# The first projection of the second block, taken by halves of the model dimension around the last expert products

### Which function is being tuned?

```python
def first_block(x, ...):                      # attention, gating unit, then a mixture of experts
    h = h + merged @ w_out[l]
    h = h + hier_moe(rms_norm(h, norm2_g[l]), ...)   # 32 experts, top 2 of one group
    return rms_norm(h, norm_f_g)              # a row scale and a gain per column

def hybrid_layer(x, ln1, w_in, ...):          # the second block
    h = rmsnorm(x, ln1)
    z = h @ w_in
    qa, ka, va, qb, kb, vb, fb, qc, kc, vc, ga, gb, gc = jnp.split(z, points, axis=-1)
```

### What does the change do?

Half 0 is the first 512 of the 1024 rows of the `vvf` weights, which meet columns 0 to 511 of `h_tok`. The load queue takes the first half of the gain and half 0 of the `vvf` weights ahead of the second half of the last quad's down weights, and the second gain half and half 1 behind them. The final quad keeps only its left down products and left scatter. `norm(2)` makes the transposes of half 0; then `vvf` takes the high products of tile 0 for half 0, the right down products, two row tiles of the high products of tile 1, the right scatter, the other two, the low products of tile 0, the transposes of half 1, the low products of tile 1, and at last half 1 of both tiles. VectorE makes the low parts of half 0 before it copies the right down products. ScalarE splits half 1 of the weights between its copies for half 0 and half 1, where before this came after all eight copies. `raw_hi` and `raw_lo` are placed in other addresses, in halves.

```diff
--- before.py
+++ after.py
...
@@ -713,6 +717,13 @@
             wo2 = a["w_o_2"][0].rearrange("(k p) n -> p k n", p=P)
             first = {"qi": QI0, "q": Q0, "k": K0, "v": V0, "su": SU0, "sv": SV0, "ga": GA0, "gb": GB0}
 
+            def load_first(half):
+
+                dst = staged3(units_one, WIDTH["vvf"])
+                ks = slice(half * KT // 2, (half + 1) * KT // 2)
+                eng.dma_start(dst[:, ks, 0:256], w_in2[:, ks, VA0:VA0 + 256]).then_inc(first_in[half], 16)
+                eng.dma_start(dst[:, ks, 256:384], w_in2[:, ks, VC0:VC0 + 128]).then_inc(first_in[half], 16)
+
             def load(n):
                 u = units[n]
                 name, i, full = u["name"], u["i"], loaded[u["stage"]]
@@ -726,11 +737,7 @@
                     w = {"wa": wa, "wb": wb, "wo": wo, "wo2": wo2}[name]
                     eng.dma_start(staged3(n), w[:, :, i * UNIT:(i + 1) * UNIT]).then_inc(full, 16)
                 elif name == "vvf":
-                    dst = staged3(n, WIDTH[name])
-                    for half in range(2):
-                        ks = slice(half * KT // 2, (half + 1) * KT // 2)
-                        eng.dma_start(dst[:, ks, 0:256], w_in2[:, ks, VA0:VA0 + 256]).then_inc(first_in[half], 16)
-                        eng.dma_start(dst[:, ks, 256:384], w_in2[:, ks, VC0:VC0 + 128]).then_inc(first_in[half], 16)
+                    load_first(1)
                 elif name == "qbkc":
                     dst = staged3(n, WIDTH[name])
                     eng.dma_start(dst[:, :, 0:256], w_in2[:, :, QB0:QB0 + 256]).then_inc(full, 16)
@@ -838,12 +845,19 @@
                 eng.wait_ge(down_b, QUADS - 2 + it0)
                 load_up(QUADS - 1, 1, 1, last=True)
                 eng.wait_ge(up_full, QUADS - 1 + it0)
-                for half in range(2):
-                    for j in range(QUAD):
-                        cols = slice(half * BANK, (half + 1) * BANK)
-                        e = QUADS * QUAD - QUAD + j
-                        eng.dma_start(expert_down(1, j, True)[:, :, cols], w_down[:, e, :, cols]).then_inc(down_last_in[half], 16)
-
+                load_last(0)
+
+            def load_last(half):
+
+                for j in range(QUAD):
+                    cols = slice(half * BANK, (half + 1) * BANK)
+                    e = QUADS * QUAD - QUAD + j
+                    eng.dma_start(expert_down(1, j, True)[:, :, cols], w_down[:, e, :, cols]).then_inc(down_last_in[half], 16)
+
+            def load_gain(half):
+
+                cols = slice(half * BANK, (half + 1) * BANK)
+                eng.dma_start(wide_g[:, cols], a["norm_f_g"][cols].unsqueeze(0).broadcast_to([P, BANK])).then_inc((normf_in, lnf_in)[half], 16)
 
             for n in range(units_one):
                 if n == STAGES:
@@ -893,6 +907,7 @@
             passes = eng.value_load(npass_i[0:1, 0:1], min_val=1, max_val=S // CAP)
             with eng.If(passes > 1):
                 with eng.Fori(1, passes) as r:
+                    load_last(1)
                     eng.wait_ge(up_a, r * QUADS)
                     load_up(0, 0, 0)
                     load_up(0, 0, 1)
@@ -904,7 +919,11 @@
                     load_up(1, 1, 1, low)
                     load_rest(r * QUADS)
 
-            eng.dma_start(wide_g[:, :], a["norm_f_g"].unsqueeze(0).broadcast_to([P, D])).then_inc(normf_in, 16)
+            load_gain(0)
+            eng.wait_ge(y_b, passes * QUADS)
+            load_first(0)
+            load_last(1)
+            load_gain(1)
 
             for n in range(units_one, len(units)):
                 if n == units_one + STAGES + 1:
@@ -913,10 +932,7 @@
                     for p in range(0, P, COPIES):
                         skewed = bass.AP(bias_rows.tensor, P - 1 - p, [[SKEW - 1, COPIES], [COPIES * SKEW, 12], [1, S]])
                         eng.dma_start(bias2[p:p + COPIES], skewed).then_inc(bias_in, 16)
-                if n == units_one:
-                    eng.wait_ge(y_b, passes * QUADS)
-                    eng.wait_ge(up_full, passes * QUADS)
-                elif n == units_one + 1:
+                if n == units_one + 1:
                     eng.wait_ge(up_a, passes * QUADS)
                 elif n > units_one + STAGES:
                     wait_split(eng, n - STAGES)
...
@@ -1110,24 +1125,22 @@
                 elif kind in ("wo", "wo2"):
                     last = by_tokens(bank, 0, BANK, i % 2, w, 0)
                 elif kind == "vvf":
+                    low, high = range(KT // 2), range(KT // 2, KT)
                     if i == 0:
-                        first_tile = bank
+                        pj_wait_free(eng, n + 1)
+                        passes = eng.value_load(npass_i[0:1, 0:1], min_val=1, max_val=S // CAP)
+                        raw_by_high(0, 0, low)
+                        last_down(passes)
+                        raw_by_high(0, 1, low[0:2])
+                        last_scatter(passes)
+                        raw_by_high(0, 1, low[2:4])
+                        raw_by_low(0, 0)
+                        norm(2, 1)
                         return
-                    for half in range(2):
-                        ks = range(half * KT // 2, (half + 1) * KT // 2)
-                        for t, b in enumerate((first_tile, bank)):
-                            for k in ks:
-                                wait_coming(k)
-                                for x in (raw_hi, raw_lo):
-                                    mm(ps[:, b, 0:388], x[:, k, t * P:(t + 1) * P], w[0][:, k, 0:388],
-                                       start=k == 0 and x is raw_hi, stop=False)
-                        wait_split(eng, s["unit"], half)
-                        for t, b in enumerate((first_tile, bank)):
-                            for k in ks:
-                                last = mm(ps[:, b, 0:388], raw_hi[:, k, t * P:(t + 1) * P], w[1][:, k, 0:388],
-                                          start=False, stop=k == KT - 1)
-                            if (t, half) == (0, 1):
-                                last.then_inc(pj_full, 1)
+                    for t in range(NT):
+                        raw_by_high(1, t, high)
+                    raw_by_low(1, 0).then_inc(pj_full, 1)
+                    last = raw_by_low(1, 1)
                 elif kind == "qbkc":
                     for m in range(2 if i == 0 else 1):
                         last = by_features(bank, m * S, w, (2 * i + m) * P)
@@ -1353,10 +1366,10 @@
                 for half in range(2):
                     gather_of(half, 1).then_inc((gather_a, gather_b)[half], 1)
 
-            def norm(i):
-
-                halves = [range(0, KT // 2), range(KT // 2, KT)] if i == 2 else [range(KT)]
-                for t, ks in [(t, ks) for ks in halves for t in range(NT)]:
+            def norm(i, half=0):
+
+                ks = range(half * KT // 2, (half + 1) * KT // 2) if i == 2 else range(KT)
+                for t in range(NT):
                     if i == 2:
                         eng.wait_ge(scaled, 2 * (ks.start // (KT // 2)) + t + 1)
                     else:
...
@@ -1386,6 +1401,46 @@
                             last = mm(ps[:, half, kk * P:(kk + 1) * P], xs_tok[:, t, k * P:(k + 1) * P],
                                       pick[:, t, :, :].rearrange("p e c -> p (e c)"), start=(t == 0), stop=(t == 1))
                     last.then_inc((gather_a, gather_b)[half], 1)
+
+            def down_half(p, half, final):
+                for f in range(2):
+                    for j in range(QUAD):
+                        last = mm(ps[CAP * j:CAP * (j + 1), half, :], act_feat[:, f, CAP * j:CAP * (j + 1)],
+                                  expert_down(p, j, final)[:, f, half * BANK:(half + 1) * BANK], start=(f == 0), stop=(f == 1),
+                                  skip_group_check=True)
+                last.then_inc((down_a, down_b)[half], 1)
+
+            def scatter_half(p, t, half):
+                return mm(ps[:, 4 + 2 * t + half, :], spread[:, t * P:(t + 1) * P],
+                          y_slots[p][:, half * BANK:(half + 1) * BANK], start=False, stop=False,
+                          skip_group_check=True)
+
+            def last_down(passes):
+
+                eng.wait_ge(down_last_in[1], passes * 64)
+                down_half(1, 1, True)
+
+            def last_scatter(passes):
+
+                eng.wait_ge(y_b, passes * QUADS + 1)
+                for t in range(NT):
+                    scatter_half(1, t, 1).then_inc((scat0, scattered)[t], 1)
+
+            def raw_by_high(half, t, ks):
+
+                for k in ks:
+                    wait_coming(k)
+                    for x in (raw_hi, raw_lo):
+                        mm(ps[:, raw_bank[t], 0:388], raw(x, k)[:, t * P:(t + 1) * P], raw_pair[0][:, k, 0:388],
+                           start=k == 0 and x is raw_hi, stop=False)
+
+            def raw_by_low(half, t):
+
+                wait_split(eng, units_one, half)
```

(95 more changed lines are left out.)

### Where does the old version spend its time?

The page is one execution under the profiler, slowest core; times in us unless marked ns, Lnnn a source line. Parts: engine busy times, 40 slices in busy tenths (PEclk is TensorE's granted clock), DMA queues, the critical chain, the costliest instruction groups (busy, mean ns, idle before and its releaser), DMA issues.

```text
span 879.5 us, 13309 instructions
## 1 busy us (share of the span) xinstructions
PE 817.6 (93%) x5226; PEld 650.2 (74%) x5227; DVE 500.8 (57%) x781; ACT 374.7 (43%) x532; POOL 93.8 (11%) x116
## 2 busy tenths in 40 slices
PE   5999999999999997696698999999999999999997
PEld 5998789878888443331232899777778999999995
DVE  5998577865573321111110777466676787776865
ACT  5433644555343301001021755546544755554632
POOL 4132000231000000000000201212260100000000
PEclk9999999999999999897899999999999999999999
DMA  9666365254989999999999994443727756555311
GB/s 293 231 208 239 143 240 193 93 173 143 384 292 390 414 422 423 422 420 421 423 423 399 304 220 175 178 147 141 192 97 241 262 186 217 170 186 184 106 49 48
DMA packets 95434, 217.46 MB, mean 247 GB/s; under 512 B 14047, under 2 KB 44893, under 8 KB 83609
## 3 DMA queue, kind: packets, MB, share of 16 engines
q1 hardware_dynamic: 94697, 215.06, 68.0%
q10 hardware_dynamic: 576, 1.44, 0.5%
q0 software_dynamic: 112, 0.30, 0.1%
HBM read 215.44 MB, written 1.34 MB: 246 GB/s over the span
## 4 chain that ended last, share of the span: by engine, by line
PE 70%; DMA 13%; DVE 8%; ACT 3%; issue 2%; SPq 2%; POOL 1%; DVEq 0%; POOLq 0%; ACTq 0%
PE ps L978 15%; PE ps L980 15%; PE ps L979 15%; DMA moe_ring<-in_w_expert_in 10%; PE ps L1546 7%; PE ps L1421 5%; PE ps L1037 2%; SPq L845 1%; DMA up_odd_d<-in_w_expert_out 1%; PE ps L1386 1%; DVE w_lo L1991 1%; PE ps L1043 1%; DMA stage_b<-in_w_up 1%; PE ps L1447 1%; PE ps L1441 1%
## 5 line engine op out<-in xcount | busy, mean ns | idle before, releaser
L1991 DVE TENSOR_TENSOR w_lo<-stage,w_hi 128x2048 fp32r<-128x2048 f32 (+1 forms) x44 | 95.8, 2216 | 26.4 <-ACT w_hi L1633 24.4
L1633 ACT ACTIVATE w_hi<-stage 128x2048 fp32r<-128x2048 f32 (+1 forms) x44 | 79.4, 1852 | 44.1 <-PE ps L980 26.6
L979 PE MATMUL ps<-w_lo,x_hi 128*128 128x512 f32 (+1 forms) x232 | 88.7, 382 | 0.0
L978 PE MATMUL ps<-w_hi,x_hi 128*128 128x512 f32 x152 | 61.0, 402 | 0.0
L980 PE MATMUL ps<-w_hi,x_lo 128*128 128x512 f32 x152 | 59.3, 390 | 0.0
L1421 PE MATMUL ps<-moe_ring,qk 128*32 128x512 f32 x304 | 48.2, 687 | 10.6 <-DMA moe_ring<-in_w_expert_in 10.6
L980 PE MATMUL ps<-x_hi,w_lo 128*128 128x256 f32 x192 | 54.3, 283 | 0.0
L979 PEld LDWEIGHTS ps<-w_lo,x_hi 128*128 128x128 f32 x232 | 43.7, 188 | 7.9
L980 PE MATMUL ps<-f_hi,w_odd 128*128 128x256 f32 x160 | 45.3, 283 | 0.0
L979 PE MATMUL ps<-f_lo,w_lo 128*128 128x256 f32 x160 | 45.3, 283 | 0.0
L979 PE MATMUL ps<-f_lo,w_odd 128*128 128x256 f32 x160 | 45.3, 283 | 0.0
(11 more groups left out here) (437 smaller groups left out, 2272.1 us busy)
## 6 DMA issues: line engine op xcount, KB each, us to landing
stage<-in_w_in SPq DMA_DIRECT2D x22, 2048.0 KB, 8.1
moe_ring<-in_w_expert_in SPq DMA_DIRECT2D x38, 1024.0 KB, 17.5
moe_ring<-in_w_expert_out SPq DMA_DIRECT2D x16, 1024.0 KB, 17.0
stage_b<-in_w_up SPq DMA_DIRECT2D x12, 1024.0 KB, 7.3
stage<-in_w_down SPq DMA_DIRECT2D x11, 1024.0 KB, 4.9
stage<-in_w_up SPq DMA_DIRECT2D x10, 1024.0 KB, 7.6
up_odd<-in_w_expert_in SPq DMA_DIRECT2D x8, 1024.0 KB, 17.7
down_odd_a<-in_w_expert_out SPq DMA_DIRECT2D x6, 1024.0 KB, 23.1
```

Source lines behind the costliest of these rows:

```text
L978: mm(out, still[0], moving[0], start=first, stop=False)
L979: mm(out, still[0], moving[1], start=False, stop=False)
L1633: act(split_pair(n)[0][:, cols], staged(n)[:, cols], ACT.Copy).then_inc(hi_ready, 1)
L1991: tt(lo[:, cols], staged(n)[:, cols], hi[:, cols].bitcast(fp32), ALU.subtract).then_inc(lo_ready, 1)
```

### What were the times without the change?

| | |
|---|---|
| time, median of 3 | 881.14 us (880.82 to 881.31) |
| the profiled execution's own time | 881.2 us |
| its span | 879.5 us |
| TensorE (PE) busy | 817.6 us, 93% |
| VectorE (DVE) busy | 500.8 us, 57% |
| ScalarE (ACT) busy | 374.7 us, 43% |
| GpSimd (POOL) busy | 93.8 us, 11% |
| moved by DMA in the slices of 22 us up to about 462 us | 420 to 423 GB/s |
| granted TensorE clock, mean | 0.981 of full |

### What did the forecast say?

Two chains, TensorE's products and ScalarE's copies, splits and row sums, were taken to bound the kernel. ScalarE's chain, with `w_odd` 2.75 us later, set a loss of about 2.5 us: 883.5 us, range 880.5 to 885.3.

### Did it help?

About level: a run takes 0.37% more time than it did.

The kernel became slower: 884.42 us (median of 6, 883.58 to 886.64) against 881.39 us (median of 6 on the same chip). The ratio is 1.0037, with a 95% interval of 1.0027 to 1.0047, so about 3 us.

The account below looks back on a forecast made before the run.

Parts of the forecast that it names:

- a loss of 2.5 us: Whole kernel: the gains and delays together were forecast to cost about 2.5 us, giving 883.5 us; slower had chance 0.58.
- a delay of ScalarE's chain: Copies, weight splits and row sums: TensorE waits only 0.3 us for the row scale, so delay reaches the end nearly whole.
- The first `vvf` product: After the left scatter, ending about 482.7: 3.1 us of scaling, transposing and copying, so it starts at 485.85 us.
- the end of the right scatter: After eight high products, right down products, four products with the copy, and scatter: 492.0 us, not 488.1.
- the start of the `qka` split: ScalarE's start of `w_odd` behind the copies for half 1: 495.9 us against 493.15, 2.75 later.
- The stretch between the last two: Right scatter's end to `w_odd`: eight products 1.5 us, transposes about 0.9, four copies, half of 3.03.
- and hide: Loads before the right down weights: about 1.0 MB more lands these weights 2.5 us later, near 485.8, without delaying TensorE.
- the 422 GB/s of the expert stage: Load rate assumed for about 1.0 MB of new loads, making the right down weights land 2.5 us later.

### Why was the prediction right, and where its reason was short?

The direction and the size held: a loss of 2.5 us, to 883.5 us, was forecast, and the kernel went from 881.39 to 884.42 us.

**Main cause.** The right down products of the last four experts, those of the second 512 columns, start at 487.81 us instead of 483.38 us, 4.4 us later. Their scatter completes the sums, and the transposes of half 1, the weight split of `qka` and the row sums follow it one after the other. That chain became 1.5 us shorter: from the start of the right scatter to the first row sum 9.15 us pass instead of 10.64, since four of the eight copies and the weight split of `vvf` no longer stand in it. So the first row sum comes 2.9 us later, and the span is 2.7 us longer.

Two bounds hold the right down products back, 1 us apart. Their weights come behind 1.05 MB of new loads: in the changed kernel's trace the last of them landed near 486.8 us, and in two kernels where TensorE had nothing else to do it got them at 486.7 and 486.9. And eight products of half 0 stand in front, whose operand needs a round of scaling, transposing and copying that ends at 486.2 us, so that they end near 487.8. With the weights alone brought early, by leaving out 1 MB of the left down weights, the kernel took 884.25 us. With the right down products alone put ahead of the products of half 0 it took 883.69, and with both 880.50. The lowest run of each says much the same: 883.58 us for the changed kernel, 883.70, 882.08 and 880.16 for these three. Neither bound is the cause by itself.

**The chain that sets the end.** The prediction said that a delay of ScalarE's chain (copies, weight splits and row sums) would reach the end nearly whole, since TensorE waits only 0.3 us for the row scale made from the row sums. That held. The first row sum moved by 2.93 us, the products that wait for the row scale by 2.97, the span by 2.7. The `qka` products moved by only 2.05 us. In the traces of the kernel before, the changed one and four others with one or two edits each, the span ends 382.4 to 383.3 us after the first row sum starts.

**The terms of the sum.** The first `vvf` product was put at 485.85 us and came at 486.20; the end of the right scatter at 492.0 and 492.5; the start of the `qka` split at 495.9 and 496.08. The stretch between the last two was put at 3.9 us and took 3.6, which made up for most of the late scatter; in that part the sum is near by luck. About 0.4 us of the shift was there before any changed product: the left down products started at 478.52 instead of 478.12 us. In the traces of the four other kernels with the new order of loads they start at 478.47 to 478.81; what makes this is not shown.

**The step that was short.** The prediction said that the new loads land their followers, the right down weights, near 485.8 us "and hide". In the changed kernel's trace nothing waits for these weights, but only because the eight products in front end still later. The weights came about 1 us later than forecast, which is after the first of those products had started, and with the products moved out of the way the loads bound nearly as late: only 0.7 us came back by medians, 1.5 us by the lowest runs. By itself, putting the loads in front, with TensorE's order as before the change, took 886.71 us against 881.75 (in its trace 3.3 us of that by the later weights and about 1.7 by a fallen clock). The forecast took the 422 GB/s of the expert stage for the new loads, 2.5 us. In the changed kernel the left and right weights landed 8.5 us apart (478.3 and 486.8), before the change 5.3 (478.0 and 483.3), so the new loads took about 3.2 us; the stretches of 3 us from 477 to 486 us show 350, 378 and 382 GB/s.

**What the change gave.** Against the new order of loads alone, the products by halves won some 2 us: 2.3 by medians (886.71 to 884.42), 2.04 at the first row sum in the two traces (501.73 to 499.69). The right down products do not start earlier for it: they start 1.13 us later (487.81 against 486.68), since the eight products stand in front. About 1.7 us come from the clock, which fell in the one trace and not in the other, and 1.5 us from the chain behind the right scatter, which became shorter. That did not pay for a start of the right down products 4.4 us later than in the kernel before. The Trainium skill's page "DMA: Bandwidth & Descriptors", section "Queues, rings and completion order", says that each DMA engine takes descriptors in the order of the ring. The trace with the loads alone agrees: the weights that were put behind were released at 486.68 us where they had been at 483.38.

**Open.** How much of the 3 us in the timed runs is a fallen clock is not known: the changed kernel's own trace shows none near the change, but its runs spread over 3 us. Whether a complete kernel can have both early right weights and the halves was not tried.

### What carries over to other kernels?

A wait at the end of a stage is no free room if what follows the wait is the chain that sets the end: work and loads put in front of the last product delay all that hangs on it. Before moving the next stage's loads ahead, ask which transfer the longest chain needs first, and let that one go first. And when two bounds stand close to one another, undoing either shows little; undo both before a cause is struck off.

### What did the runs show of the hardware?

Near the change, from 474 to 504 us, TensorE's granted clock was 1.00 in four of the six traces and fell in two, behind short waits. In the kernel with the new order of loads alone it was 0.61 of full, and then 0.82, in the two stretches of 3 us after TensorE had waited 3.25 us for weights. In the changed kernel with the right down weights brought early it was 0.55 after a wait of 1.62 us, and the eight products behind that wait took 2.9 us instead of 1.6. The lower of its two levels is 1.2 GHz, half of the full 2.4, so 0.55 is a stretch almost wholly at the lower one. The same wait of 1.62 us in the changed kernel itself, and one of 2.33 us with the right down products put first, were followed by no fall (1.00). With that fall the right down products started 1.4 us later than in the changed kernel (489.21 against 487.81 us), and the first row sum 1.6 us later (501.32 against 499.69).

The Trainium skill's page "TensorE: Matmul & The Clock Gate", section "Part 1: The HAM clock gate (the "warmup" mystery)", says that the clock is low after idleness, that activity releases it, and that how many products run slow at a kernel's start differs from run to run of the same kernel. What the runs show fits: the same wait of 1.62 us with a fall in one kernel (0.55) and none in the other (1.00), and four runs of the kernel with the loads alone whose mean granted clock, over the whole span, goes from 0.982 to 0.976 as their time goes from 885.82 to 888.23 us. No kernel here has two traces, so a fall in one run and none in another of the same kernel is not shown.
